# One layer of a hybrid decoder: x is loaded first, and the adaptive norm's weights are summed on the vector engine

### What is the reference?

```python
mod = jax.nn.silu(c) @ w_ada[l] + b_ada[l]                 # (1, 1024) @ (1024, 6144)
shift1, scale1, gate1, shift2, scale2, gate2 = jnp.split(mod[:, None, :], 6, axis=-1)
h = rms_norm(x, norm1_g[l]) * (1 + scale1) + shift1
proj = h @ w_in[l]                                         # then two mixers, w_out, and 16 experts
```

### Which lines change?

x's four loads are put ahead of those of `w_ada`; the four blocks of `w_ada` have a buffer each (the fourth in `ao`, which is not yet in use), so none waits. The vector engine forms, for each row, the sum over k of block k times `scol[:, k]` (silu(c) of that partition), in eight passes over 128x512, and TensorE sums over the partitions by four products with one column of ones, which leave the result as columns. `csil`, `row`, the row copies and the transposes of rows go.

```diff
--- before.py
+++ after.py
@@ -174,23 +174,22 @@
             return m.enter_context(nc.semaphore(name))
 
         ccol, cexp = sb("ccol", [P, KD]), sb("cexp", [P, KD])
-        csil = sb("csil", [P, KD, P])
-        wada = sb("wada1", [P, 3, KD, HALF])
+        wada = [sb(f"wada1{n}", [P, KD, HALF]) for n in range(3)] + [c["ao"]]
+        acc = sb("asum", [P, 4, HALF])
         xt = sb("xt", [P, NT, D])
         sq = sb("sq", [P, D])
         h = sb("h", [P, 2, D])
-        row = sb("row", [P, 2, HALF])
         ss, rs = sb("ss", [P, NT]), sb("rs", [P, NT])
         bg = sb("bg", [3 * KD, P])
         bgT = sb("bgT", [P, 3 * KD])
         col = sb("col", [P, 2 * KD])
 
-        s_c, s_bg, s_const, s_csil, s_eps = (sem(f"n_{n}") for n in ("c", "bg", "const", "csil", "eps"))
+        s_c, s_bg, s_const, s_eps = (sem(f"n_{n}") for n in ("c", "bg", "const", "eps"))
         s_w, s_x = [sem(f"n_w{r}") for r in range(4)], [sem(f"n_x{i}") for i in range(NT // 2)]
+        s_w3 = sem("n_w3b")
         s_cexp, s_v, s_sq, s_rt, s_h, s_tr, s_ev0, s_ev1 = (
             sem(f"n_{n}") for n in ("cexp", "v", "sq", "rt", "h", "tr", "ev0", "ev1"))
-        s_row, s_rc, s_rt4, s_bt, s_col, s_pool = (
-            sem(f"n_{n}") for n in ("row", "rc", "rt4", "bt", "col", "pool"))
+        s_acc, s_cp, s_bt, s_col, s_pool = (sem(f"n_{n}") for n in ("acc", "cp", "bt", "col", "pool"))
         pairs = a["x"][0].rearrange("(j t p) d -> j p t d", t=2, p=P)
         w_ada = a["w_ada"][0].rearrange("(p k) n -> p k n", k=KD)
 
@@ -202,11 +201,15 @@
                 sp.dma_start(ccol[:, :], a["c"][0].rearrange("(p k) -> p k", k=KD)).then_inc(s_c, 16)
                 sp.dma_start(bg[0:2 * KD, :], a["b_ada"][0, 0:2 * D].rearrange("(k p) -> k p", p=P)).then_inc(s_bg, 16)
                 sp.dma_start(bg[2 * KD:, :], a["norm1_g"][0].rearrange("(k p) -> k p", p=P)).then_inc(s_bg, 16)
+                for j in range(NT // 2):
+                    sp.dma_start(xt[:, 2 * j:2 * j + 2], pairs[j]).then_inc(s_x[j], 16)
                 for n, r in enumerate(order):
-                    sp.dma_start(xt[:, 2 * n:2 * n + 2], pairs[n]).then_inc(s_x[n], 16)
-                    if n == 3:
-                        sp.wait_ge(s_row, 1)
-                    sp.dma_start(wada[:, n % 3], w_ada[:, :, r * HALF:(r + 1) * HALF]).then_inc(s_w[r], 16)
+                    cols = slice(r * HALF, (r + 1) * HALF)
+                    if n < 3:
+                        sp.dma_start(wada[n][:, :, :], w_ada[:, :, cols]).then_inc(s_w[n], 16)
+                    else:
+                        sp.dma_start(wada[n][:, 0:4], w_ada[:, 0:4, cols]).then_inc(s_w[n], 16)
+                        sp.dma_start(wada[n][:, 4:], w_ada[:, 4:, cols]).then_inc(s_w3, 16)
                 load_head_t(sp, a, c, 0)
                 load_head_v(sp, a, c, 0)
 
@@ -267,17 +270,12 @@
                 v.then(dve.tensor_scalar(cexp[:, :], cexp[:, :], 1.0, None, ALU.add))
                 v.then(dve.reciprocal(cexp[:, :], cexp[:, :]))
                 v.then(dve.tensor_tensor(c["scol"][:, :], cexp[:, :], ccol[:, :], ALU.mult))
-                dve.tensor_copy(csil[:, :, :], over(c["scol"][:, :], 2, [P, KD, P])).then_inc(s_csil, 1)
 
                 def h_out(i):
 
                     dve.wait_ge(s_tr, 2 * i + 2)
                     dve.tensor_copy(c["hT"][:, 4:8, i * P:(i + 1) * P],
                                     ps[:, 5 + 2 * (i % 2)].rearrange("p (k t) -> p k t", t=P)).then_inc(s_ev1, 1)
-
-                def row_out(n):
-                    dve.wait_ge(s_row, n + 1)
-                    dve.tensor_copy(row[:, n % 2], ps[:, n % 2]).then_inc(s_rc, 1)
 
                 for i in range(NT):
                     dve.wait_ge(s_rt, i + 1)
@@ -287,21 +285,27 @@
                     dve.tensor_scalar(h[:, i % 2], xt[:, i], rs[:, i:i + 1], None, ALU.mult).then_inc(s_h, 1)
                     if i:
                         h_out(i - 1)
-                    if i == ADA_AT[0]:
-                        row_out(0)
-                    if i == ADA_AT[1]:
-                        row_out(1)
                 h_out(NT - 1)
                 dve.wait_ge(s_bt, 1)
-                v.then(dve.tensor_copy(bgT[:, :], ps[:, 4, 0:3 * KD]))
+                v.then(dve.tensor_copy(bgT[:, :], ps[:, 1, 0:3 * KD]))
+
+                def row_sums(n):
+
+                    dve.wait_ge(s_w[n], 16)
+                    v.then(dve.tensor_scalar(acc[:, n], wada[n][:, 0], c["scol"][:, 0:1], None, ALU.mult))
+                    for k in range(1, KD):
+                        if n == 3 and k == 4:
+                            dve.wait_ge(s_w3, 16)
+                        v.then(dve.scalar_tensor_tensor(acc[:, n], wada[n][:, k], c["scol"][:, k:k + 1], acc[:, n],
+                                                        ALU.mult, ALU.add))
+                    dve.nop().then_inc(s_acc, 1)
 
                 def columns(n):
 
-                    dve.wait_ge(s_rt4, 2 * n + 2)
-                    turned = ps[:, 2:4].rearrange("p b (k t) -> p b k t", t=P)
+                    dve.wait_ge(s_cp, 2 * n + 2)
                     sh, sc = (slice(o + 4 * n, o + 4 * n + 4) for o in (0, KD))
-                    v.did(dve.tensor_tensor(col[:, sh].unsqueeze(2), turned[:, 0, :, 0:1], bgT[:, sh].unsqueeze(2), ALU.add))
-                    v.then(dve.tensor_tensor(col[:, sc].unsqueeze(2), turned[:, 1, :, 0:1], bgT[:, sc].unsqueeze(2), ALU.add))
+                    v.did(dve.tensor_tensor(col[:, sh], ps[:, 0, sh], bgT[:, sh], ALU.add))
+                    v.then(dve.tensor_tensor(col[:, sc], ps[:, 0, sc], bgT[:, sc], ALU.add))
                     v.then(dve.scalar_tensor_tensor(col[:, sc], col[:, sc], 1.0, bgT[:, 2 * KD + 4 * n:2 * KD + 4 * n + 4],
                                                     ALU.add, ALU.mult))
                     dve.nop().then_inc(s_col, 1)
@@ -311,38 +315,31 @@
                         v.did(dve.tensor_scalar(c["hT"][:, k], c["hT"][:, k], col[:, KD + k:KD + k + 1],
                                                 col[:, k:k + 1], ALU.mult, ALU.add))
 
+                row_sums(0)
+                row_sums(1)
+                columns(0)
                 dve.wait_ge(s_ev0, NT)
                 dve.wait_ge(s_ev1, NT)
-                columns(0)
-                row_out(2)
                 modulate(0)
-                row_out(3)
+                row_sums(2)
+                row_sums(3)
                 columns(1)
                 modulate(1)
 
             @block.tensor
             def _(pe):
-                def product(n):
-
-                    r = order[n]
-                    pe.wait_ge(s_w[r], 16)
-                    if n >= 2:
-                        pe.wait_ge(s_rc, n - 1)
-                    for k in range(KD):
-                        last = pe.matmul(ps[:, n % 2], csil[:, k], wada[:, n % 3, k], start=(k == 0), stop=(k == KD - 1))
-                    last.then_inc(s_row, 1)
-
-                def turn_row(n):
-                    pe.wait_ge(s_rc, n + 1)
-                    if n >= 2:
-                        pe.wait_ge(s_col, 1)
+                def add_up(n):
+
+                    pe.wait_ge(s_acc, n + 1)
                     for k in range(4):
-                        last = pe.transpose(ps[:, 2 + n % 2, k * P:(k + 1) * P], row[:, n % 2, k * P:(k + 1) * P],
-                                            c["ident"][:, :])
-                    last.then_inc(s_rt4, 1)
+                        j = 4 * order[n] + k
+                        last = pe.matmul(ps[:, 0, j:j + 1], acc[:, n, k * P:(k + 1) * P], c["ones"][:, 0:1],
+                                         start=True, stop=True)
+                    last.then_inc(s_cp, 1)
 
                 pe.wait_ge(s_const, 4)
-                pe.wait_ge(s_csil, 1)
+                pe.wait_ge(s_bg, 32)
+                pe.transpose(ps[:, 1, 0:3 * KD], bg[:, :], c["ident"][0:3 * KD, 0:3 * KD]).then_inc(s_bt, 1)
                 for i in range(NT):
                     pe.wait_ge(s_h, i + 1)
                     for b in range(2):
@@ -352,22 +349,8 @@
                             last = pe.transpose(ps[:, 4 + 2 * (i % 2) + b, k * P:(k + 1) * P],
                                                 h[:, i % 2, (4 * b + k) * P:(4 * b + k + 1) * P], c["ident"][:, :])
                         last.then_inc(s_tr, 1)
-                    for n in range(2):
-                        if i == ADA_AT[n]:
-                            product(n)
-                pe.wait_ge(s_ev0, NT - 1)
-                pe.wait_ge(s_bg, 32)
-                pe.transpose(ps[:, 4, 0:3 * KD], bg[:, :], c["ident"][0:3 * KD, 0:3 * KD]).then_inc(s_bt, 1)
-                turn_row(0)
-                turn_row(1)
-                product(2)
-                product(3)
-                turn_row(2)
-                turn_row(3)
-
-
-
-ADA_AT = (3, 6)
+                for n in range(4):
+                    add_up(n)
 
 
 def hgrn(nc, a, c, ps):
```

### What does the profiler show before the change?

One profiled execution on the slowest core, in us unless ns is written; L12 is line 12 of the kernel. 1 busy time (PEld: TensorE's weight loads), 2 busy tenths in 40 slices (PEclk: granted clock), 3 DMA queues, 4 the chain that ended last, 5 costly groups with the idle time before them and its releaser, 6 DMA issues. The chain is left out here.

```text
span 1541.1 us, 20725 instructions
## 1 busy us (share of the span) xinstructions
PE 1321.5 (86%) x6495; PEld 1062.9 (69%) x6496; DVE 876.1 (57%) x1183; ACT 579.0 (38%) x1100; POOL 209.0 (14%) x159
## 2 busy tenths in 40 slices
PE   5897989898937999999998789946999999999970
PEld 3364676757936778877786578835778888888750
DVE  3344878789762434443435444467765765557855
ACT  4113332323322354335434312116654644446620
POOL 0000000000014512442244000001000000000104
PEclk9998999999978999999998599957999999999985
DMA  9311111100016222112212122328996766666968
GB/s 339 72 28 28 28 28 27 27 0 0 1 47 241 76 76 75 54 27 68 75 54 110 30 76 88 122 93 282 368 356 223 274 231 246 246 237 245 360 230 327
DMA packets 120384, 212.47 MB, mean 138 GB/s; under 512 B 33152, under 2 KB 49560, under 8 KB 120352
## 3 DMA queue, kind: packets, MB, share of 16 engines
q1 hardware_dynamic: 107968, 166.96, 31.7%
q0 software_dynamic: 7920, 28.84, 5.0%
q10 hardware_dynamic: 4464, 16.25, 2.6%
HBM read 179.54 MB, written 32.51 MB: 138 GB/s over the span
## 5 line engine op out<-in xcount | busy, mean ns | idle before, releaser
L160 PE MATMUL ps<-wq,hT 128*128 128x192 f32 x1024 | 182.7, 333 | 14.2 <-ACT cols L933 8.4
L160 PEld LDWEIGHTS ps<-wq,hT 128*128 128x128 f32 x1024 | 167.8, 192 | 20.2 <-ACT cols L933 13.7
L1080 DVE TENSOR_TENSOR ps<-ps,causal 128x128 f32<-128x128 f32 x64 | 19.1, 299 | 193.0 <-PE ps L1125 190.1
L730 PE MATMUL ps<-cols,hT 128*128 128x256 f32 (+1 forms) x512 | 114.3, 381 | 7.6 <-ACT ug L468 7.6
L727 PE MATMUL ps<-hT,cols 128*128 128x512 f32 x256 | 117.3, 615 | 3.4 <-PEq L199 3.4
L730 PEld LDWEIGHTS ps<-cols,hT 128*128 128x128 f32 x512 | 96.1, 190 | 22.5 <-ACT ug L468 8.8
L1512 DVE TENSOR_TENSOR low_d<-raw_d,high_d 128x1024 fp32r<-128x1024 f32 x64 | 74.1, 1219 | 46.6 <-ACT high_d L1507 46.6
L727 PEld LDWEIGHTS ps<-hT,cols 128*128 128x128 f32 x256 | 49.6, 198 | 61.9 <-issue 61.9
L1507 ACT CAST high_d<-raw_d 128x1024 fp32r<-128x1024 f32 x64 | 62.3, 1046 | 72.1 <-issue 55.5
L914 POOL TENSOR_TENSOR wada<-wada,scol 128x4096 f32<-128x4096 f32 x8 | 56.1, 7017 | 239.9 <-PE ps L1161 219.2
L1512 DVE TENSOR_TENSOR low_g<-raw_g,high_g 128x1024 fp32r<-128x1024 f32 x64 | 74.1, 1219 | 23.0 <-ACT high_g L1507 18.7
(11 more groups left out here) (328 smaller groups left out, 2715.3 us busy)
## 6 DMA issues: line engine op xcount, KB each, us to landing
raw_g<-in_w_gate_dram SPq DMA_DIRECT2D x16, 2048.0 KB, 10.9
raw_u<-in_w_up_dram SPq DMA_DIRECT2D x16, 2048.0 KB, 11.3
raw_d<-in_w_down_dram SPq DMA_DIRECT2D x16, 2048.0 KB, 14.9
wada<-in_w_ada_dram SPq DMA_DIRECT2D x12, 2048.0 KB, 13.2
y_dram<-y ACTq DMA_DIRECT2D x23, 512.0 KB, 7.0
cols<-in_w_in_dram SPq DMA_DIRECT2D x16, 512.0 KB, 5.2
y_dram<-blank POOLq DMA_DIRECT2D x15, 512.0 KB, 11.6
wq<-in_w_in_dram SPq DMA_DIRECT2D x24, 256.0 KB, 4.2
```

The source lines that it names most:

```text
L160: last = pe.matmul(ps[:, bank, 0:3 * DH], c["hT"][:, k, i * P:(i + 1) * P], c["wq"][:, k].rearrange("p a d -> p (a d)"), start=(k == 0), s ...
L730: last = pe.matmul(out[:, 0:width], c["hT"][:, k, (u - 4) * P:(u - 3) * P], wv[:, k, 0:width], start=(k == 0), stop=(k == KD - 1))
L1080: v.then(dve.tensor_tensor(d, d, c["causal"][:, :], ALU.add))
```

### What were the times without the change?

| what | us |
|---|---|
| time, median of 3 (lowest to highest) | 1542.51 (1542.43 to 1543.57) |
| span of the profiled execution | 1541.1 |
| last piece of `hT` modulated (start 62.50, 2.37 for two pieces) | 64.87 |
| first product of `hgrn` starts | 65.34 |
| TensorE busy, 0 to 60 us | 41.1 |
| vector engine busy, 0 to 60 us | 17.4 |

### Faster or slower?

The edit hardly moved the run time (-0.38%).

| what | before | after |
|---|---|---|
| time, median of 7 (lowest to highest), us | 1542.51 (1538.09 to 1544.27) | 1536.01 (1533.44 to 1539.31) |
| ratio, with its 95% interval | | 0.9962 (0.9948 to 0.9976) |
| last piece of `hT` modulated, us | 64.87 | 60.14 |
| first product of `hgrn`, us | 65.34 | 60.76 |
| span of the profiled execution, us | 1541.1 | 1537.6 |

The kernel is 6.5 us faster by the medians, 5.9 by the ratio and 3.7 to 8.0 by its interval. The profiled execution of the changed kernel was its slowest of the seven, so the two spans lie only 3.5 apart.

The account below looks back on a forecast made before the run. A serial TensorE chain forming the adaptive norm's rows was taken to bound the first 65 us. Forecast: 27.8 + 22.0 + 2.8 + 1.5 + 2.4 = 56.5 against 64.9, 8.4 us less, so 1534.1 us, range 1531.0 to 1538.0.

Parts of the forecast that it names:

- a serial chain of TensorE that forms the rows: Bound of the first 65 us before the change; TensorE's last two rows begin at 46.60, 32 products, 13.90 us.
- The tile loop at its own pace: With x alone, 2.1 us a tile; vector engine through its eighth tile near 27.5, bgT at 27.8.
- All weights there before their turn: Loads for the row sums: all weights should arrive before they are needed; no time was added for waits.
- The price of a row: Vector engine's sums: multiply-add 0.72 us, scale 0.43, so 5.5 us a row and 22.0 for four.
- One-column products and columns: After the vector engine's sums: four one-column products and the columns, 1.4 us, counted twice.
- 56.5: Forecast end of the adaptive norm stage in us, against 64.9 before, or 8.4 us less.
- Nothing behind it is changed, so the saving reaches the end: After the norm: projections already ran at half pace at first, so the 8.4 us should reach the kernel's end.
- The way to the other side: Projections: nearly idle TensorE stays slow, some 38 more slow ones give back 11.6 us, 1545.7 us; slower had chance 0.03.

### Why the prediction held in its time, and which of its steps missed

The change was forecast to save 8.4 us (1534.1, range 1531 to 1538) and saved 6.5 (1536.01, interval of the ratio 0.9948 to 0.9976). The mechanism was half right, and that the time fell so near the forecast was in part luck: the stage itself gave 4.7 us and not 8.4, which alone would have made 1537.8, just inside the range. About 1.3 more came from projections that ran at half clock for a shorter time, which the forecast had put at nothing, and the last 0.5 us lies within the scatter of single executions.

**The main cause.** The kernel gets faster because the tile loop of the norm runs through without anything in it (over at 26.7 us instead of 46.3), and the four rows are then formed in one block. In the kernel before, the vector engine copied each finished row out before it scaled the next tile, and TensorE stood still for 1.64, 0.36, 1.15 and 1.64 us ahead of the last four tiles. It does not get faster because the vector engine sums them. With the wide products left on TensorE, x loaded first and all products behind the last tile, the kernel took 1535.68 us and the modulated `hT` was complete at 59.37, against 1536.01 and 60.14 for the change. With x first but the products still between the tiles it took 1541.31, ratio to before 0.9994 (0.9974 to 1.0014). With the vector engine's sums but the old order of loads it took 1548.43, slower than before. In these runs neither half did it alone: x early with the products between the tiles, or nothing between the tiles with x late. The second was run only with the vector engine's sums; TensorE's products behind the loop with the old order of loads were not, and neither was a move of the row copies alone.

**What bounds the stage before: the prediction named a serial chain of TensorE that forms the rows.** The place was right, the reason too narrow. The wide products (64 instructions, 29.1 us) were in the chain, but they could stay there: what was saved were the waits around them and the half clock at which a row between the tiles began (the first row took 8.19 us in the kernel before, the later ones 7.03). Put in their place with the old order of loads, the vector engine's 24.5 us of sums made the kernel slower.

**The tile loop at its own pace.** Right and a little cautious: the sums began at 26.83, where 27.8 was forecast, 1.0 less. The late squares came 1.84 apart.

**All weights there before their turn.** Right: no row sum waited for a load.

**The price of a row, forecast at 5.5 us from plain passes.** This is one of the mis-sized terms. A multiply-add over 128x512 took 752 ns and one came every 787, the scale 483; two rows took 12.25 us, so four took 24.5 instead of 22.0, 2.5 more. The Trainium skill, "VectorE: DVE Perf Modes", section on the TRN2 errata, gives (N + 151)/0.96 ns for a fp32 two-operand add, 691 for N = 512. The trace agrees for plain passes (684) and shows 752 for the form with a scalar, 61 above that figure; in the 1024-column form the distance is the same (1284 against an estimate of 1224 from that formula).

**One-column products and columns, forecast at 1.4 us a time.** The other mis-sized term: 2.51 and 2.43, 2.1 more together. Four such products took 1.87 us at a granted clock of 0.50 (1.2 GHz), to which TensorE had fallen while it waited for the sums. With unread wide products beside the sums the clock stood at 1.00 and the same four took 0.95. The sum is then 56.5 - 1.0 + 2.5 + 2.1 = 60.1, the measured 60.14.

**Nothing behind it is changed, so the saving reaches the end.** Right in kind. The stage gave 4.7 us. Where the 28 multiply-adds were left out, the stage was over a further 19.7 us earlier, and 750 us later the lead over the changed kernel was 20.7. The difference between 4.6 at the first projection and 6.5 in the median has one piece that the trace shows: the projections start at half clock in both kernels, for about 6.1 us before and 3.6 after, and the first 64 of their instructions took 30.74 and 29.47 us, 1.3 less. The rest is smaller than the scatter of single executions. The profiled pair shows how large that is: at the last attention projection (start 813.8 and 807.2) the changed kernel leads by 6.6 us, and 60 us later, where the last head's output is scaled (871.6 and 869.1), by 2.5. No line of the change acts there. These are the stretches of 20 us there, taken 7 us earlier in the changed kernel to make up for that lead, first of the kernel before (time, then busy us of PE, PEld, DVE, ACT, POOL, then clock, DMA share, GB/s):

```profile
820.00:840.00 20.00, 14.64 (x91) 11.45 (x92) 13.26 (x24) 6.11 (x15) 14.22 (x4) 0.82 0.29 120
840.00:860.00 20.00, 20.00 (x61) 14.07 (x60) 6.85 (x13) 8.07 (x14) 2.50 (x2) 0.50 0.00 1
860.00:880.00 20.00, 12.96 (x68) 10.67 (x66) 7.83 (x13) 5.11 (x9) 1.57 (x3) 0.67 0.13 29
```

and of the changed kernel:

```profile
813.00:833.00 20.00, 17.08 (x88) 12.80 (x88) 11.69 (x22) 6.25 (x15) 13.27 (x3) 0.73 0.32 129
833.00:853.00 20.00, 19.59 (x61) 14.46 (x62) 7.86 (x15) 8.42 (x16) 3.44 (x3) 0.50 0.00 0
853.00:873.00 20.00, 15.60 (x61) 12.73 (x60) 6.76 (x12) 3.96 (x6) 0.00 (x0) 0.50 0.00 1
```

In the first and the last of them the changed kernel had a lower granted clock (0.73 and 0.50 against 0.82 and 0.67), and TensorE was busy for 17.08 and 15.60 us with fewer instructions than the other did in 14.64 and 12.96.

**The way to the other side, a TensorE that stays slow for some 38 projections more.** It did not come: fewer ran slow than before, 4 instructions instead of 7, and no run here shows a count near 38. The price was also read from a mixture: of the first 18 instructions, 11.0 us in all, the 7 at half clock took 0.85 us each and the others 0.43. The Trainium skill, "TensorE: Matmul & The Clock Gate", section "What's actually happening", calls the number of slow products at a start "run-variable". Six kernels here, one profiled execution of each, had 7, 4, 3, 3, 6 and 3 weight loads with a gap of 0.52 us before them, instead of 0.24, at the start of the projections, and those where TensorE had formed the rows (7, 3, 3) don't differ from those where it had waited for the vector engine (4, 6, 3). That fits the page, but no run here profiles one kernel twice, so the 1.3 us that the changed kernel gained there may be chance as well.

### What carries over to other kernels?

When a change moves work to another engine and reorders the loads and the program at once, price the reordering alone first: here the old engine, with x loaded first and its products in one block behind the loop, was as fast (1535.68 against 1536.01 us). Two rows of products between the tiles of this three-engine loop cost 4.6 us more than the same rows behind it (the stage ended at 63.93 against 59.37), as the loop had to start again behind each and the first row began at half clock. And where a busy engine is relieved by another, count the new chain in the same detail, small products at the relieved engine's idle clock included.

### What did the runs show of the hardware?

- A fp32 multiply-add with a per-partition scalar takes 752 ns over 128x512, a plain two-operand pass 684 and a scale alone 483; in a chain of dependent multiply-adds one came every 787.
- Four fp32 products of one column (eight instructions) took 0.95 us at clock 1.00 and 1.87 at 0.50: such small products still follow the clock.
- TensorE falls to half clock between stages even behind a long busy stretch: in the kernel before it was at 1.00 until 64 us and ran the projections at 0.50 from 66 to 70 us, after 3.40 us idle; after 0.45 and 0.69 us idle, in the two runs with unread products, it began them at full pace.
- Some 2.9 us gained by the second output of the projections (3.2 less the 0.35 by which that execution's tile loop was early) by keeping TensorE busy did not show in the median (1537.66 against 1536.01 us). Why was not settled.
